# Differential attention with both maps on row halves, and latent attention with scores moved to SBUF and two query tiles on column halves

## The diff under test

DA: the scores of both maps are issued in turns (map 1, map 2, for each part of the keys), on rows 0 to 63 and 64 to 127, into the two `mm` buffers. VectorE moves each from PSUM to SBUF in one instruction that also yields the row minimum (queries are scaled by a negative factor); ScalarE takes the exponential in SBUF. VectorE mixes with one full-width instruction in place of two, since the division by the first map's row sum is put off to the final normalisation. The buffers are handed over by semaphores of this stage, and the pipeline is one item deeper.

MLA: scores are moved to SBUF in the same way, and the `mm` buffer is free after the move. The value product is transposed: values are the stationary operand (64 columns), probabilities the moving one, and two query tiles of a head are issued in turns on column halves 0 to 63 and 64 to 127. The result has channels on partitions, so the final turn of the output tiles is left out. The inverse row sums are spread over 64 columns, turned by one transpose per pair of tiles, copied to SBUF and multiplied in.

```diff
+        ml_p = [view(10496, T), view(10496 + T, T), view(14848, T)]
+        ml_pt = [[pt[:, 0, :], pt[:, 1, :]], [tmp[2][:, :], rstd[:, :]]]
...
+                def da_tiles(i):
+                    return list(range(5)) if i // DA_H < LT else [PRT + 1]
+
+                def da_score(i):
                     t, hd = divmod(i, DA_H)
-                    j = MM["da_s"] + 2 * i + m
-                    r = slice(m * DH, (m + 1) * DH)
-                    wait_mm_empty(pe, l, j)
-                    for lo, hi, at in latent_keys(t):
-                        last = pe.matmul(mm[j % 2][:, at:at + hi - lo], da_q[r, hd, t * P:(t + 1) * P],
-                                         da_k[r, hd, lo:hi], start=True, stop=True)
-                    last.then_inc(mm_full[j % 2], 1)
-
-
-                for s in range(DA_N + 2):
-                    i = s - 2
+                    if i > 0:
+                        pe.wait_ge(da_moved, l * 2 * DA_N + 2 * i)
+                    parts = latent_keys(t)
+                    for lo, hi, at in parts:
+                        for m in range(2):
+                            r = slice(m * DH, (m + 1) * DH)
+                            last = pe.matmul(mm[m][:, at:at + hi - lo], da_q[r, hd, t * P:(t + 1) * P],
+                                             da_k[r, hd, lo:hi], start=True, stop=True)
+                            if (lo, hi, at) == parts[-1]:
+                                last.then_inc(da_scored, 1)
+
+                for s in range(DA_N + 3):
                     if s < DA_N:
-                        da_score(s, 0)
-                    if i >= 0:
-                        n_tiles = 5 if i // DA_H < LT else 1
+                        da_score(s)
+                    if 2 <= s < DA_N + 2:
+                        i = s - 2
                         pe.wait_ge(p_mixed, l * DA_N + (i + 1))
-                        wait_t_empty(pe, l, TR["da"] + DA_TP[i])
-                        for b in range(n_tiles):
-                            last = pe.transpose(tp[:, b * P:(b + 1) * P], da_p[i % 2][0][:, b * P:(b + 1) * P], ident)
-                        last.then_inc(t_full, 1)
-                    if s < DA_N:
-                        da_score(s, 1)
-                    if i >= 0:
+                        if i > 0:
+                            pe.wait_ge(da_copied, l * DA_N + i)
+                        for b in range(len(da_tiles(i))):
+                            last = pe.transpose(tp[:, b * P:(b + 1) * P], da_p1[i % 3][:, b * P:(b + 1) * P], ident)
+                        last.then_inc(da_turned_p, 1)
+                    if s >= 3:
+                        i = s - 3
                         t, hd = divmod(i, DA_H)
-                        o = OO["da"] + i
-                        wait_t_read(pe, l, TR["da"] + DA_TP[i])
-                        wait_o_empty(pe, l, o)
-                        for b in range(n_tiles):
-                            last = pe.matmul(oo[o % 2][:, 0:P], pt[:, i % 2, b * P:(b + 1) * P],
-                                             da_v[:, b if t < LT else PRT + 1, hd * P:(hd + 1) * P],
-                                             start=(b == 0), stop=(b == n_tiles - 1))
-                        last.then_inc(o_full[o % 2], 1)
+                        pe.wait_ge(da_copied, l * DA_N + i + 1)
+                        if i >= 2:
+                            pe.wait_ge(da_kept, l * DA_N + i - 1)
+                        tiles = da_tiles(i)
+                        for b, tile in enumerate(tiles):
+                            last = pe.matmul(oo[i % 2][:, 0:P], pt[:, i % 2, b * P:(b + 1) * P],
+                                             da_v[:, tile, hd * P:(hd + 1) * P],
+                                             start=(b == 0), stop=(b == len(tiles) - 1))
+                        last.then_inc(da_valued, 1)
 
...
-                attention(l, MLA_N, mla_score, lambda i: 5 if i % TT < LT else 1,
-                          lambda i: wait_mm_read(pe, l, mla_s(i)), lambda i: ml_p[i % 2],
-                          lambda i, b: ml_v[:, b if i % TT < LT else PRT + 1, (i // TT) * MV:(i // TT + 1) * MV],
-                          MV, TR["mla"], MLA_TP, OO["mla"], lambda s: None)
+                def mla_turn(i):
+                    wait_t_empty(pe, l, TR["mla"] + i)
+                    pe.wait_ge(ml_exped, l * MLA_N + i + 1)
+                    for b in range(5 if i % TT < LT else 1):
+                        last = pe.transpose(tp[:, b * P:(b + 1) * P], ml_p[i % 3][:, b * P:(b + 1) * P], ident)
+                    last.then_inc(t_full, 1)
+
+                def mla_value(u):
+                    items = mla_items(u)
+                    hd, t = divmod(items[0], TT)
+                    o = OO["mla"] + u
+                    wait_t_read(pe, l, TR["mla"] + items[-1])
+                    wait_o_empty(pe, l, o)
+                    tiles = list(range(5)) if t < LT else [PRT + 1]
+                    for b, tile in enumerate(tiles):
+                        for n in range(len(items)):
+                            pe.matmul(oo[o % 2][n * MV:(n + 1) * MV, 0:P], ml_v[:, tile, hd * MV:(hd + 1) * MV],
+                                      ml_pt[u % 2][n][:, b * P:(b + 1) * P],
+                                      start=(b == 0), stop=(b == len(tiles) - 1))
+                    pe.wait_ge(ml_inv_ready, l * MLA_U + u + 1)
+                    pe.transpose(oo[o % 2][:, P:2 * P], ml_rb[u % 3], ident).then_inc(o_full[o % 2], 1)
+
+                for s in range(MLA_N + 3):
+                    if s < MLA_N:
+                        mla_score(s)
+                    if 2 <= s < MLA_N + 2:
+                        mla_turn(s - 2)
+                    if s >= 3 and mla_last(s - 3) is not None:
+                        mla_value(mla_last(s - 3))
 
                 def mla_turned():
-                    for t in range(TT):
-                        turn_outputs(l, TR["mla"] + MLA_TO[t], ml_otok[:, t, :], o_ready, l * 2 * TT + 2 * TT)
-                    wait_t_read(pe, l, TR["mla"] + MLA_TO[TT - 1])
+                    pe.wait_ge(ml_done, l + 1)
 
...
+                def da_exps(i):
+                    width = T if i // DA_H < LT else P
+                    for m in range(2):
+                        act.wait_ge(da_moved, l * 2 * DA_N + (2 * i + m + 1))
+                        p_ = (da_p1[i % 3] if m == 0 else da_p2[i % 2])[:, 0:width]
+                        total = da_s1[:, i:i + 1] if m == 0 else da_s2[:, i % 2:i % 2 + 1]
+                        act.activation(p_, p_, ACT.Exp, bias=da_nm[:, i % 2, m:m + 1], scale=-1.0, accum_out=total)
+                        act.drain()
+                        act.sem_inc(da_exped, 1)
+
+                def da_copy(i):
+                    width = T if i // DA_H < LT else P
+                    act.wait_ge(da_turned_p, l * DA_N + i + 1)
+                    if i >= 2:
+                        act.wait_ge(da_valued, l * DA_N + i - 1)
+                    copy(pt[:, i % 2, 0:width], tp[:, 0:width]).then_inc(da_copied, 1)
...
+                def mla_exp(i):
+                    width = T if i % TT < LT else P
+                    wait_mm_read(act, l, mla_s(i))
+                    p_ = ml_p[i % 3][:, 0:width]
+                    act.activation(p_, p_, ACT.Exp, bias=ml_nm[:, i:i + 1], scale=-1.0, accum_out=ml_sum[:, i:i + 1])
+                    act.drain()
+                    act.sem_inc(ml_exped, 1)
+
+                def mla_copy(i):
+                    width = T if i % TT < LT else P
+                    u, n = mla_unit(i)
+                    wait_t_full(act, l, TR["mla"] + i)
+                    copy(ml_pt[u % 2][n][:, 0:width], tp[:, 0:width]).then_inc(t_empty, 1)
...
+                def da_move(i):
+                    width = T if i // DA_H < LT else P
+                    for m in range(2):
+                        dve.wait_ge(da_scored, l * 2 * DA_N + (2 * i + m + 1))
+                        if m == 0 and i >= 3:
+                            dve.wait_ge(da_turned_p, l * DA_N + i - 2)
+                        if m == 1 and i >= 2:
+                            dve.wait_ge(p_mixed, l * DA_N + i - 1)
+                        dve.tensor_tensor_reduce((da_p1[i % 3] if m == 0 else da_p2[i % 2])[:, 0:width],
+                                                 mm[m][:, 0:width], da_zero.to_broadcast([P, width]), 1.0, 3.0e38,
+                                                 ALU.add, ALU.min, da_nm[:, i % 2, m:m + 1]).then_inc(da_moved, 1)
+
                 def mix(i):
 
                     width = T if i // DA_H < LT else P
-                    s0 = 16 + 2 * (i % 4)
-                    for m in range(2):
-                        wait_mm_read(dve, l, MM["da_s"] + 2 * i + m)
-                    dve.reciprocal(stat[:, s0:s0 + 2], stat[:, s0:s0 + 2])
+                    dve.wait_ge(da_exped, l * 2 * DA_N + 2 * (i + 1))
+                    c = slice(i % 2, i % 2 + 1)
+                    dve.reciprocal(da_c[:, c], da_s2[:, c])
```

(172 more changed lines are left out.)

75 lines of the change are left out of this document (15 added, 60 removed).

## The program it belongs to

```python
def diff_attention(q1, q2, k1, k2, v, lam, scale):      # 4 heads, two maps of width 64, values of width 128
    def one(qs):
        b1, b2 = qs
        a1 = jax.nn.softmax(jnp.einsum('bqhd,bkhd->bhqk', b1, k1).astype(jnp.float32) * scale, axis=-1)
        a2 = jax.nn.softmax(jnp.einsum('bqhd,bkhd->bhqk', b2, k2).astype(jnp.float32) * scale, axis=-1)
        return jnp.einsum('bhqk,bkhd->bqhd', (a1 - lam * a2).astype(v.dtype), v)
...
    o = diff_attention(q1, q2, k_all[..., :DA_DH], k_all[..., DA_DH:], v_all, lam, DA_DH ** -0.5)
    o_da = (rms_norm(o, p['da_subln']) * (1.0 - lam_init)).reshape(B, S, DA_OUT)
...
    # latent attention: 8 heads, query and key 64 + 32 wide, values of width 64
    o_mla = softmax_attention(q_m, k_m, kv[..., MLA_NOPE:], (MLA_NOPE + MLA_ROPE) ** -0.5).reshape(B, S, MLA_OUT)
```

## Where the time went without the edit

| | before |
|---|---|
| median of 3 (lowest to highest) | 3603.19 us (3599.39 to 3653.07) |
| profiled execution: its own time, and its span | 3633.48 us, 3631.7 us |
| PE (TensorE products) busy | 3332.3 us, 92% |
| PEld (TensorE weight loads) busy | 2347.9 us, 65% |
| DVE (VectorE) busy | 2282.9 us, 63% |
| ACT (ScalarE) busy | 1695.1 us, 47% |
| mean granted TensorE clock | 0.919 of full speed |
| chain that ended last | PE 80%, DVE 8%, ACT 5%, issue 3% |

### Profiler output for the unedited kernel

The page is one execution under the profiler, slowest core; times in us unless marked ns, Lnnn a source line. Parts: engine busy times, 40 slices in busy tenths (PEclk is TensorE's granted clock), DMA queues, the critical chain, the costliest instruction groups (busy, mean ns, idle before and its releaser), DMA issues.

```text
span 3631.7 us, 44636 instructions
## 1 busy us (share of the span) xinstructions
PE 3332.3 (92%) x15734; PEld 2347.9 (65%) x15734; DVE 2282.9 (63%) x2968; ACT 1695.1 (47%) x2481; POOL 0.2 (0%) x4
## 2 busy tenths in 40 slices
PE   6989999898988999999889989999999799999994
PEld 2466675676746777777536567666676477777773
DVE  6444534456537888888772445344665478898884
ACT  5423233315115777777571331332141277777773
POOL 0000000000000000000000000000000000000000
PEclk9986898999998999999999569998999799999996
DMA  8410010001134888888781001100202178888881
GB/s 303 153 53 1 31 50 24 24 25 60 35 110 161 320 314 297 306 310 313 249 290 47 29 1 57 48 1 25 83 1 99 47 269 318 308 311 305 318 319 55
DMA packets 276468, 550.99 MB, mean 152 GB/s; under 512 B 13608, under 2 KB 19424, under 8 KB 275680
## 3 DMA queue, kind: packets, MB, share of 16 engines
q1 hardware_dynamic: 273024, 543.32, 41.8%
q10 hardware_dynamic: 3296, 5.67, 0.4%
HBM read 537.52 MB, written 11.44 MB: 151 GB/s over the span
## 4 chain that ended last, share of the span: by engine, by line
PE 80%; DVE 8%; ACT 5%; issue 3%; ACTq 2%; DVEq 2%; DMA 0%; SPq 0%
PE mm L1259 25%; PE mm L781 13%; PE mm L739 11%; PE mm L783 4%; PE mm L920 4%; PE mm L867 3%; PE mm L1030 2%; DVE w_lo L1790 2%; PE mm L811 2%; PE oo L944 2%; PE mm L1225 2%; PE oo L834 2%; PE oo L1238 2%; ACT scratch L1334 1%; ACTq L1726 1%
## 5 line engine op out<-in xcount | busy, mean ns | idle before, releaser
L1790 DVE TENSOR_TENSOR w_lo<-ring,w_hi 128x1024 fp32r<-128x1024 f32 x864 | 1028.6, 1221 | 100.3 <-ACT w_hi L1334 80.2
L1334 ACT ACTIVATE w_hi<-ring 128x1024 fp32r<-128x1024 f32 x864 | 909.6, 1060 | 299.7 <-PE mm L1259 258.8
L1334 ACT ACTIVATE dw_hi<-ring 128x512 fp32r<-128x512 f32 (+1 forms) x168 | 104.4, 627 | 621.5 <-PE mm L783 619.1
L1790 DVE TENSOR_TENSOR dw_lo<-ring,dw_hi 128x512 fp32r<-128x512 f32 (+1 forms) x168 | 114.9, 689 | 371.9 <-ACT dw_hi L1334 371.6
L781 PE MATMUL mm<-h_hi,dw_lo 128*128 128x512 f32 (+1 forms) x672 | 327.9, 488 | 13.4 <-DVE dw_lo L1790 7.5
L783 PEld LDWEIGHTS mm<-h,ring 128*128 128x128 f32 (+1 forms) x1344 | 256.6, 191 | 61.3
L1874 DVE TENSOR_REDUCE stat<-mm 128x1 f32<-128x640 f32 (+1 forms) x160 | 114.5, 717 | 261.0 <-PE mm L920 145.5
L739 PE MATMUL mm<-scratch,ring 128*128 128x512 f32 (+3 forms) x896 | 273.5, 460 | 2.9 <-ACT scratch L1334 2.9
L781 PE MATMUL mm<-h_hi,dw_hi 128*128 128x512 f32 (+1 forms) x672 | 269.8, 401 | 0.0
L781 PE MATMUL mm<-h_lo,dw_hi 128*128 128x512 f32 (+1 forms) x672 | 267.9, 399 | 0.0
L783 PE MATMUL mm<-h,ring 128*128 128x128 f32 (+1 forms) x1344 | 260.8, 276 | 0.0
(11 more groups left out here) (239 smaller groups left out, 5323.4 us busy)
## 6 DMA issues: line engine op xcount, KB each, us to landing
ring<-in_w_ff SPq DMA_DIRECT2D x384, 1024.0 KB, 5.8
ring<-in_w_ada SPq DMA_DIRECT2D x48, 1024.0 KB, 5.8
ring<-in_w_gate SPq DMA_DIRECT2D x24, 1024.0 KB, 6.6
ring<-in_w_in SPq DMA_DIRECT2D x16, 1024.0 KB, 10.5
ring<-in_w_o SPq DMA_DIRECT2D x8, 1024.0 KB, 7.5
x_spill<-x SPq DMA_DIRECT2D x2, 2560.0 KB, 10.2
ring<-in_w_br_da SPq DMA_DIRECT2D x4, 1024.0 KB, 6.6
ring<-in_w_br_mla SPq DMA_DIRECT2D x4, 1024.0 KB, 6.2
```

What stands on the lines that cost most here:

```text
L1334: return act.activation(out, in_, ACT.Copy, scale=scale)
L1790: return dve.tensor_tensor(out, in0, in1, op)
```

## A guess before measuring

The prediction took both attentions to be bound by TensorE. Some 100 us from DA, about 45 from MLA's heads and about 10 from omitted output turns made 155 us saved, giving 3450 us, range 3400 to 3545.

## Measured

The kernel now needs 3.9% less time.

| | before | after |
|---|---|---|
| median (lowest to highest), 4 runs each | 3628.13 us (3599.39 to 3656.53) | 3476.69 us (3475.30 to 3479.73) |
| profiled execution, span | 3631.7 us | 3473.5 us |
| PE busy | 3332.3 us, 92% | 3142.9 us, 90% |
| DVE busy / ACT busy | 2282.9 / 1695.1 us | 2289.6 / 1699.7 us |
| mean granted TensorE clock | 0.919 | 0.953 |

The kernel is faster: ratio 0.9609, 95% interval 0.951 to 0.9708. The starts of the first scores show where. From the first scores of DA to those of MLA it took 321.6 us before and 260.0 after in the first layer, 333.0 and 260.1 in the second: 134 us saved in both. From the first scores of MLA to those of SW it took 287.8 us before and 274.4 after in the first layer, 287.7 and 274.0 in the second: 27 us saved.

The account below looks back on a forecast made before the run.

Parts of the forecast that it names:

- the row halves bring the clock back: DA: score products on row halves were expected to stay near full clock, as SW with halves does; before, 0.50.
- differential attention, 100 us forecast: DA: about 80 us a layer against 130, saving some 100 us in both layers.
- An item was put at 4 us, with VectorE as its limit: DA: TensorE needs 3.5 us at full clock; VectorE's two moves, mix and small ones, roughly 3.9, set the limit.
- A move of 640 columns, estimated at 0.95 us from one of 384: DA: VectorE's move of scores, about 0.95 us each, two an item, scaled from 0.61 us for 384 columns.
- 45 us from its loops: MLA: 2.5 to 3 us saved for a head of 22.5; sixteen heads save about 45 us.
- 10 from the output turns: MLA: leaving out the output turns saves about 10 us.
- the size of the saved products: MLA: two items' values, 2 x 1.23 us, become about 1.25 plus a 0.14 transpose, about 0.55 us saved an item.
- the 0.14 that was put in: MLA: the transpose added to each paired set of values was taken to cost 0.14 us.
- The price of a head, given as 22.5 us: MLA: a head was taken to last 22.5 us before the change, of which 2.5 to 3 us would be saved.
- the overlap: MLA: saved value products, with earlier free score buffers, were taken to shorten a head by 2.5 to 3 us.

## Looking back

### Why the prediction was right in its sum and wrong in several of its steps

**The main cause is TensorE's clock in differential attention.** Before, DA ran at a granted clock of 0.50 (1.2 GHz) for 102 us of the first layer and 133 us of the second, and a latent item took 8.55 us. After, that level lasted 10 us at the start of DA in each layer, the latent items that were left ran at 1.00 (2.4 GHz), and one took 3.6 us. Of the 158 us between the two profiled spans, 134 lie between the first scores of DA and those of MLA. What the clock is worth was measured twice on the kernel before. With the score products on all 128 rows and no other line changed (both maps then get the sum of their scores) it took 3532 us against 3652. With the four groups of products merely in another order it took 3554 against 3648.

**Right: the forecast of 3450 us, 3400 to 3545, held 3477**, and so did the direction and the place of most of the gain. That the sum came so near is in part luck: differential attention gave 34 us more than was forecast and latent attention 28 less.

**Wrong in its reason: that the row halves bring the clock back.** The prediction took it from windowed attention, which uses halves and runs near full clock. With both maps on the same rows, so that no pair overlaps (map 2 then repeats the scores of map 1), the changed kernel took 3519 us; its clock still came back, 24 us after it had fallen where the changed kernel took 10, and stayed at 1.00 for the other latent items. What pairing itself is worth is the 42 us to 3477: a latent item of 4.17 us became 3.6, the time at 0.50 is 14 us shorter in each layer, and the two score products took 1.35 us at full clock where on the same rows they took 2.42. The Trainium skill ("TensorEngine Tiling (Array Packing)", Theoretical Speedup) puts two-fold tiling at up to 2x; the trace agrees with 1.8.

What the runs show in its place, unnamed in the prediction, is first of all the order of the products. Before, a product on 64 rows stood between turns and values; after, the two, which use all 128 rows, follow each other. The kernel before with that order alone, unpaired, had the clock at 1.00 after 17 us. The changed kernel with the old order back, and the scores of the maps apart, stayed at 0.50 for 126 us in the second layer and took 3582 us. In its first layer it rose after 31 us, though. Over all these runs, the clock came back 10 to 24 us after its fall at the start of DA where turns and values were together (both layers of four kernels), and 31 to 133 us after it where a score product on 64 rows stood between them (both layers of two). Order is not the whole of it: with the order of before and the scores on all 128 rows, the clock did not fall at the start of DA in the first layer and was low for 3 us in the second. Why it rises after 31 us in one layer and 126 us in another was not settled.

Buffers that come free early matter beside the order. With pairing and the new order in the old pipeline the kernel took 3580 us, 26 more than with the new order alone: TensorE waited 1.1 us an item for score buffers held until the exponential and 0.8 us for the copy of the turned probabilities, and the clock moved between its levels.

**Mis-sized: differential attention, 100 us forecast, 134 measured.** The stage was put at 130 us a layer before and 80 after; it took 134 and 145 us in the two layers before, and 73 after. An item was put at 4 us, with VectorE as its limit; it took 3.6. A move of 640 columns, estimated at 0.95 us from one of 384, took 0.82. In 40 us of the stage PE was busy 35.5, DVE 33.3 and ACT 32.3 us, and VectorE is not the limit: in the chain that ended last, from 262 to 290 us, TensorE's products hold 46%, ScalarE's exponentials and copies 34%, and VectorE's moves 0.3% (waits at its queue 9%).

**Wrong: latent attention, 45 us from its loops and 10 from the output turns forecast, 27 measured in all**, of which about 7 come from the two loops and about 20 from behind them. Two steps failed in the loops. The first is the size of the saved products, put at some 22 us a layer: PE's time in the values fell from 46.6 to 27.0 us in the first layer, but the added transposes took back 8.3, so 11.3 were saved, a part of it by a mean clock of 0.95 in place of 0.90. One transpose took 0.33 us, not the 0.14 that was put in. (The price of a head, given as 22.5 us, was misread too: six heads between the rotations at 568.30 and 686.26 us took 19.7 each. No term hangs on it.) The second is the overlap. The work of values now comes every second item, and in the item between nothing stands between two turns but a score product, while there is one buffer `tp` for turns. TensorE's waits ahead of the turns grew from 7.1 to 19.9 us in the first layer, and the loop itself fell only from 150.7 to 148.0 us. With ScalarE's copy put ahead of its exponential, its part of these waits fell from 10.1 to 3.1 us and the time to 3454 us. Behind the loops the gain was larger than forecast: the turns of the output tiles (five groups, from 718.7 to 726.7 us before) are gone.

**How the clock fell, and what did not raise it.** In the kernel before, TensorE stood idle for 3.7 us ahead of the first scores of the second layer, and the clock was 0.50 from about there on (timeline of TensorE, idle time in brackets):

```profile
2006.96 1.44 PE L920 MATMUL mm<-scratch 64*128 64x512 f32 x8 [3.67 <-DVE scratch L1790]
```

The Trainium skill ("TensorE: Matmul & The Clock Gate", Part 1, What's actually happening) calls the reduced clock the default state and says that activity of the array releases it. The trace agrees with the fall behind an idle stretch. But then TensorE was busy without a gap (40.00 us of 40, 2060 to 2100 us) and did not get the clock back for 133 us; here the measurement decides. Nor does the idle stretch alone decide the fall: in the first layer TensorE was idle for 3.67 us ahead of DA both in the kernel before and in that with the scores on all rows, and over the next 10 us the mean clock was 0.54 in the one and 1.00 in the other.

### What to carry to other kernels

Read the granted clock beside the busy time: a stage that is 100% busy at 0.50 has a factor of two to give, and the order of its products may be all that it takes. Before crediting an overlap for a better clock, run the new kernel with the overlap alone taken away. And where saved work turns into waits for a single buffer, look at what stands ahead of its release on the engine that empties it: moving one copy ahead of one exponential was worth 22 us, more than the paired value products had brought to their loops (about 7).

### What had not been expected of the hardware

The same instructions, in the same order, ran at either clock for long stretches: with the old order in the changed kernel, 30 us at 1.00 in the first layer (282 to 312 us) and 50 us at 0.50 in the second (2012 to 2062 us), with PE busy 95% and 100%. The kernel before also spread more from run to run, 3599 to 3657 us, than the changed one, 3475 to 3480; in seven runs beside the experiments its mean clock was 0.920 in the fastest (3633 us) and 0.911 in the slowest (3657 us).
